# Sample attention: the query row is spread over the partitions by TensorE instead of by a broadcast transfer

## The chip, the cores and the metric

The kernel runs on one core of one Trainium2 chip. The metric is the device time of one execution in microseconds. Three runs of the kernel before gave 1195.88, 1195.98 and 1200.64 us, median 1195.98 us.

## The reference, cut to what matters

A two-layer decoder trunk makes one step for a prompt of 512 positions and for eight samples with one new token each. Layer 0 is attention, layer 1 an mLSTM. The change lies in the attention of the samples: each of the eight has 256 past positions in two pages of a paged cache, and its new token makes position 257. For one sample (b) and one head (h) of 8, with a head size of 128:

```python
q = rope(rmsnorm(q.reshape(B, T, A_HEADS, A_HEAD_DIM), q_g), pos)
k_past = cache_k[j, page_table].reshape(DEC_BATCH, n_pages * PAGE_SIZE, A_HEADS, A_HEAD_DIM)
k_all = jnp.concatenate([k_past, k], axis=1)
s = jnp.einsum('bqhd,bkhd->bhqk', q, k) * scale      # here: 8 samples x 8 heads x 257 scores
p = jax.nn.softmax(s, axis=-1)
o = jnp.einsum('bhqk,bkhd->bqhd', p, v)
return x + (o * jax.nn.silu(g)) @ w_out, k, v
```

All of it is in float32. With 256 past positions the block that the selection could leave out is always kept, so all 257 scores count.

## The kernel before, in words

The program is a row of stages with a barrier of all engines between them: constants, prompt attention with the projections of both groups (`build_attention`), then `build_sample_attention_and_out` (lines 718 to 987), which the change touches, then the mLSTM stages. The stage runs from about 304 to 414 us of the span. No scheduler orders it: each engine has its own list of instructions, written out by hand, and semaphores tie the lists together.

What the stage does, engine by engine:

- **SyncE** issues the transfers (lines 764 to 801). Each sample has two pages of keys and two of values, every page 128 positions on 128 partitions with 1024 numbers each, 512 KB. Keys of samples 0 to 3 are loaded before the stage begins. `load_q(b)` (line 767) reads the sample's query row of 1024 numbers from `q_rows` in HBM and writes it to all 128 partitions of one of two buffers `q_bcast`, again 512 KB. After `score_done` has told of sample b, SyncE issues what may reuse the buffers: keys of sample b+4 or values of sample b, then the query row of sample b+2.
- **ScalarE** issues on its own queue (lines 805 to 809), in this order: the gain of the next norm (`m_gain`), four transfers of 32 KB into `smp` (queries, new keys, new values and gates of the eight samples, one sample on each of 8 partitions), then the prompt's residual rows `x` (2 MB) and the samples' residual rows.
- **VectorE** runs, for each sample b, `score_of(b)` (line 841): it multiplies the keys [128 x 2048] by the query row in place (line 846) and sums over each head (line 847). After it comes `take(b)` (line 850, its instruction is line 858), which adds group b of the output product to `x`. After `take(1)` come the products of query and own key (lines 874 and 875). The order is score 0, take 0, score 1, take 1, own product, score 2, take 2, and so on to score 7; `take(7)` is later.
- **TensorE** runs `out_group(g)` (line 931, matmul line 939): the output product of the prompt, two groups for each of four tiles of 128 rows, eight matmuls of 128x128 by 128x512 each, in one of two banks of `out_ps`. Group g waits until take g-2 has emptied its bank. After groups 0 to 6 it waits for all eight scores (line 947), transposes them (line 949), and runs group 7. Then come the softmax on VectorE and ScalarE, the products with the values (line 968), the samples' own output groups 8 and 9, and the norm of the next layer. The tail of the stage hangs on the transposed scores.

Group 0 and 1 need no take. `take(0)` alone waits for `x` (line 856). The PSUM tiles are `out_ps` (two banks), `sp_ps` (two banks), `os_ps` (one) and `norm_ps_b` (two banks, in `Norm`, line 147); `sp_ps` and `norm_ps_b` are not used before the transposed scores.

Of the kernel before, what the change touches and what calls it, by code (L numbers as in the profile page):

```python
# [10 lines left out]
ALU = mybir.AluOpType  # L11
# [4 lines left out]
P = 128  # L16
D_MODEL, SEQ, DEC, PAST, PAGE = 1024, 512, 8, 256, 128
# [8 lines left out]
NPG = PAST // PAGE  # L26
# [18 lines left out]
def need(eng, sem, value):  # L45

    if isinstance(value, int) and value <= 0:
        return
    eng.wait_ge(sem, value)
# [661 lines left out]
def load_pages(sp, c, cache, dst, b, sem):  # L711

    for g in range(NPG):
        page = sp.value_load(c.pages[0:1, NPG * b + g:NPG * b + g + 1], min_val=0, max_val=cache.shape[0] - 1)
        sp.dma_start(dst[:, g, :], cache[ds(page, 1), :, :].rearrange("a p n -> (a p) n")).then_inc(sem, 16)


def build_sample_attention_and_out(nc, c, io):
# [3 lines left out]
    with ExitStack() as ctx:  # L722
        m = Mem(nc, ctx)
        wo = c.w_out
        x = m.sb("x", [P, TT, D_MODEL])
        smp = m.sb("smp", [DEC, 4, D_MODEL])
        gain = m.sb("m_gain", [P, KT])
        kc = c.k_pages
        vc = m.sb("v_pages", [P, 4, NPG, D_MODEL])
        qb = m.sb("q_bcast", [P, 2, D_MODEL])  # L730
        score = m.sb("score", [P, NPG, DEC, A_HEADS])
        own_prod = smp[:, 1, :]
        own = m.sb("own", [DEC, A_HEADS])
# [10 lines left out]
        nm = Norm(nc, m, c, x, c.hT, gain, [taken] * TT, [2 * (t + 1) for t in range(TT)], "_b",  # L744
                  (gain_in := m.sem("gain_in"), 16))
        out_ps = m.ps("out_ps", [P, 2, 512])
        sp_ps = m.ps("sp_ps", [P, 2, 512])
        o_ps = m.ps("os_ps", [P, 512])
        q_in = [m.sem(f"q_in{j}_b") for j in range(2)]
        (v_in0, v_in1, v_in2, v_in3, score_done, out_done, own_kept, own_back,  # L750
         sc_turned, max_ready, p_exp, p_normed, p_turned, p_taken, at_ready, v_used, os_ready, os_gated, os_turned,
         os_taken, own_pk, own_pb, x1_stored, step, picked, zeroed, x_in, smp_in) = (m.sem(n + "_b") for n in (
# [1 line left out]
             "own_kept", "own_back", "sc_turned", "max_ready", "p_exp", "p_normed", "p_turned", "p_taken",  # L754
             "at_ready", "v_used", "os_ready", "os_gated", "os_turned", "os_taken", "own_pk", "own_pb", "x1_stored",
             "step", "picked", "zeroed", "x_in", "smp_in"))
        k_in, v_in = c.k_in, (v_in0, v_in1, v_in2, v_in3)

        def v_of(b):
            return vc[:, b] if b < 4 else kc[:, b - 4]  # L760
# [2 lines left out]

        @block.sync
        def _(sp):
            def load_q(b):
                sp.dma_start(qb[:, b % 2, :], io.q_rows[b, :].partition_broadcast(P)).then_inc(q_in[b % 2], 16)

            def load_k(b):
                load_pages(sp, c, io.cache_k, kc[:, b % 4], b, k_in[b % 4])  # L770

            def load_v(b):
                load_pages(sp, c, io.cache_v, v_of(b), b, v_in[b % 4])

            load_q(0)
            load_q(1)
            load_v(0)
            load_v(1)
            for b in range(DEC):
                sp.wait_ge(score_done, b + 1)  # L780
                if b < 4:
                    load_k(b + 4)
                else:
                    load_v(b)
                if b + 2 < DEC:
                    load_q(b + 2)
                if b in (2, 3):
                    load_v(b)

            sp.wait_ge(p_normed, 2)  # L790
            sp.dma_start(io.own_cells, own_p[:]).then_inc(own_pk, 16)
            sp.wait_ge(own_pk, 16)
            sp.dma_start(own[:], io.own_cells.rearrange("(b h) a -> b (h a)", b=DEC)).then_inc(own_pb, 16)
            for t in range(NT):
                sp.wait_ge(taken, 2 * (t + 1))
                sp.dma_start(io.x1_p[t * P:(t + 1) * P, :], x[:, t, :]).then_inc(x1_stored, 16)
            for s in range(2):
                load_xm_weights(sp, c, io, 0, s)
            sp.wait_ge(taken, 2 * TT)
            sp.dma_start(io.x1_s, x[0:DEC, NT, :]).then_inc(x1_stored, 16)  # L800
            sp.wait_ge(x1_stored, 16 * TT)
# [33 lines left out]
        def _(dve):  # L835
            chain = Chain(dve, step)
# [4 lines left out]
            def score_of(b):  # L841

                dve.wait_ge(k_in[b % 4], 32 * (b // 4 + 1))
                dve.wait_ge(q_in[b % 2], 16 * (b // 2 + 1))
                k = kc[:, b % 4]
                chain(nc.vector.tensor_tensor(k, k, qb[:, b % 2:b % 2 + 1, :].broadcast_to([P, NPG, D_MODEL]), ALU.mult))
                nc.vector.tensor_reduce(score[:, :, b, :], k.rearrange("p g (h d) -> p g h d", h=A_HEADS), AX_X,
                                        ALU.add).then_inc(score_done, 1)

# [10 lines left out]
            def take_sample():  # L860
# [4 lines left out]
                    chain(nc.vector.tensor_tensor(cols, cols, out_ps[QUADS[j], :, :], ALU.add))  # L865
                nc.vector.tensor_tensor(cols, cols, out_ps[QUADS[3], :, :], ALU.add).then_inc(taken, 2)

            for b in range(DEC):
                score_of(b)
                if b < DEC - 1:  # L870
                    take(b)
                if b == 1:
                    dve.wait_ge(smp_in, 16 * 4)
                    chain(nc.vector.tensor_tensor(own_prod, smp[:, 0, :], smp[:, 1, :], ALU.mult))
                    nc.vector.tensor_reduce(own[:], by_head(own_prod), AX_X, ALU.add).then_inc(own_kept, 1)
# [41 lines left out]
            for j in range(4):  # L917
                last = nc.vector.tensor_tensor(by_quad[:, :, j, :], by_quad[:, :, j, :],
                                               o_ps[QUADS[j], 0:2 * A_DIM].rearrange("p (n d) -> p n d", n=2), ALU.add)
# [10 lines left out]
        @block.tensor  # L930
        def _(pe):
            def out_group(g):
                t, n = divmod(g, 2)
                p = rows(t)
                if g >= 2:
                    pe.wait_ge(taken, min(g - 1, 2 * NT))
                for h in range(A_HEADS):
                    out, sums = (slice(0, P), 1) if t < NT else (QUADS[h % 4], 4)
                    last = nc.tensor.matmul(out_ps[out, g % 2, :], c.oT[:, h, t * P:t * P + p],  # L939
                                            wo[:, h, n * 512:(n + 1) * 512], start=(h < sums), stop=(h >= A_HEADS - sums))  # L940
                last.then_inc(out_done, 1)

            for half in range(2):
                pe.wait_ge(c.w_out_in[half], 16)
            for g in range(2 * NT - 1):
                out_group(g)
            pe.wait_ge(score_done, DEC)
            for g in range(NPG):
                last = nc.tensor.transpose(sp_ps[0:N_ROW, 0, g * P:(g + 1) * P],
                                           score[:, g].rearrange("p b h -> p (b h)"), c.ident[:])  # L950
            last.then_inc(sc_turned, 1)
            out_group(2 * NT - 1)
            pe.wait_ge(zeroed, 2)
            for j in range(4):
                nc.tensor.matmul(o_ps[QUADS[j], :], zero[:], wo[:, 0, 0:512], start=True, stop=True)
            pe.wait_ge(p_normed, 1)
            for g in range(NPG):
                last = nc.tensor.transpose(sp_ps[:, 1, g * N_ROW:(g + 1) * N_ROW], prob[:, g * P:(g + 1) * P],
                                           c.ident[0:N_ROW, 0:N_ROW])
            last.then_inc(p_turned, 1)  # L960

            def values(b):
                pe.wait_ge(v_in[b % 4], 32 * (b // 4 + 1))
                pe.wait_ge(at_ready, b + 1)
                for g in range(NPG):
                    for h in range(A_HEADS):
                        cols = o_ps[QUADS[h % 4], (h // 4) * A_DIM:(h // 4 + 1) * A_DIM]
                        last = nc.tensor.matmul(cols, p_at[:, b % 2, g, h, :], v_of(b)[:, g, h * A_DIM:(h + 1) * A_DIM],
                                                start=False, stop=True, skip_group_check=True)
                last.then_inc(v_used, 1)  # L970

            nm.tensor_turn(pe, 0)
            for b in range(DEC):
                values(b)
                if b in (1, 3, 5):
                    nm.tensor_turn(pe, b // 2 + 1)
            pe.wait_ge(v_used, DEC)
            pe.sem_inc(os_ready, 1)
            pe.wait_ge(os_gated, 1)
            for h in range(A_HEADS):  # L980
                last = nc.tensor.transpose(sp_ps[:, 0, h * DEC:(h + 1) * DEC], o_s[:, h * A_DIM:(h + 1) * A_DIM],
                                           c.ident[0:DEC, 0:DEC])
            last.then_inc(os_turned, 1)
            pe.wait_ge(os_taken, 1)
            out_group(2 * NT)
            out_group(2 * NT + 1)
            nm.tensor_turn(pe, NT)


def load_xm_weights(sp, c, io, h, s, part=0):  # L990

    view = io.m_w_in.rearrange("(k p) n -> p k n", p=P)
    sp.dma_start(c.w_xm[:, s], view[:, :, ds(part * M_WIDTH + h * M_DIM + s * 2 * P, 2 * P)]).then_inc(c.w_xm_in[s], 16)
# [1360 lines left out]
```

## Time and profile before

| | |
|---|---|
| median of three runs | 1195.98 us |
| the profiled execution's own time | 1195.74 us |
| its span, first to last instruction | 1194.0 us |
| TensorE busy | 1090.0 us (91%) |
| VectorE busy | 584.4 us (49%) |
| mean granted clock of TensorE | 0.963 |
| the stage of the change | 304.2 to 414.3 us |
| TensorE busy in it (304.4 to 414.3) | 80.35 us |

The busy share of TensorE is an average over all stages. In the stage of the change TensorE stands still for about 30 of 110 us, so what bounds that stage has to be read there: from the timeline, and from what ended each idle stretch. A record of a float32 matmul is one of two that the profile shows for it: 16 matmuls stand as 32 records.

### The profile page before, as it was taken

The page shows a single profiled execution, that of the slowest core. Times are in us where ns is not written, and L with a number is a line of the kernel's source. Part 1 is how long each engine was busy: PE and PEld are TensorE (multiplying, and loading weights), DVE is VectorE, ACT ScalarE, POOL GpSimd, SP SyncE. Part 2 cuts the span into 40 slices and gives each one's busy share as a digit, 9 for nine tenths or more (in the row PEclk, how much of TensorE's full clock was granted, in tenths as well). Part 3 has the DMA queues.
Part 4 walks back from the last instruction along what each step waited for, and adds up shares of the span by engine and source line. Part 5 has one row for each costly group of instructions (what it writes and reads, how often), then busy time and mean ns, then how long its engine had stood idle before and what let it go on. Part 6 is the DMA issues. An engine that isn't in the chain of part 4 may idle for free. (4 is left out here: it accounts for less than half of the span.)

```text
span 1194.0 us, 14729 instructions
## 1 busy us (share of the span) xinstructions
PE 1090.0 (91%) x4981; PEld 714.9 (60%) x4981; DVE 584.4 (49%) x992; ACT 342.1 (29%) x641; POOL 173.9 (15%) x148
## 2 busy tenths in 40 slices
PE   5899999996796599999599999999999999996998
PEld 3677777774343387777464477346843585444776
DVE  4555555556376455444343653463444444457332
ACT  4334434423001011111245205430333224423210
POOL 5433444311000000000210111010100101010000
PEclk9999999997898799999799999999999999996999
DMA  8222223344676234444329942797249922983221
GB/s 238 71 83 70 67 68 87 89 159 159 235 281 208 70 67 143 143 142 180 110 96 314 352 123 89 238 340 207 89 162 335 285 72 71 326 291 142 71 71 72
DMA packets 140525, 191.59 MB, mean 160 GB/s; under 512 B 28482, under 2 KB 81586, under 8 KB 138902
## 3 DMA queue, kind: packets, MB, share of 16 engines
q1 hardware_dynamic: 112790, 156.25, 40.1%
q0 software_dynamic: 5808, 24.35, 6.2%
q10 hardware_dynamic: 21872, 10.28, 3.1%
q8 instruction: 32, 0.52, 0.2%
q14 instruction: 23, 0.19, 0.0%
HBM read 135.73 MB, written 55.24 MB: 160 GB/s over the span
## 5 line engine op out<-in xcount | busy, mean ns | idle before, releaser
L1814 DVE SCALAR_TENSOR_TENSOR state<-state,s_all,outer 128x1024 f32<-128x1024 f32 x64 | 81.2, 1283 | 107.2 <-DMA state<-in_state_C 82.1
L2003 PE MATMUL tok_ps<-w_og,hT 128*128 128x512 f32 (+1 forms) x320 | 121.5, 598 | 0.0
L1326 PE MATMUL xm_ps<-hT,shared 128*128 128x260 f32 x512 | 118.6, 391 | 1.5 <-PEq L111 1.2
L629 PE MATMUL pj<-w_hi_a,h_hi_a 128*128 128x512 f32 x256 | 107.1, 418 | 5.2 <-POOL w_lo_a L454 5.2
L1326 PEld LDWEIGHTS xm_ps<-hT,shared 128*128 128x128 f32 x512 | 97.7, 193 | 22.5 <-issue 5.5
L1674 ACT ACTIVATE outer<-v_bcast,k_cols 128x512 f32<-128x512 f32 x128 | 81.9, 711 | 86.3 <-DMA v_bcast<-keep_v_rows 84.6
L629 PE MATMUL pj<-w_lo_a,h_hi_a 128*128 128x512 f32 x256 | 101.9, 398 | 0.0
L629 PE MATMUL pj<-w_hi_a,h_lo 128*128 128x512 f32 x256 | 101.5, 397 | 0.0
L454 POOL TENSOR_TENSOR w_lo_a<-w_in,w_hi_a 128x1024 fp32r<-128x1024 f32 x32 | 77.9, 2457 | 90.5 <-ACT w_hi_a L329 51.4
L2003 PEld LDWEIGHTS tok_ps<-w_og,hT 128*128 128x128 f32 (+1 forms) x320 | 48.7, 169 | 70.1 <-issue 63.8
L1937 PE MATMUL col_ps<-hT,shared 128*128 128x260 f32 x384 | 86.7, 384 | 0.0
L1937 PEld LDWEIGHTS col_ps<-hT,shared 128*128 128x128 f32 x384 | 72.0, 190 | 13.2 <-issue 2.6
L939 PE MATMUL out_ps<-w_in,oT 128*128 128x512 f32 (+1 forms) x160 | 65.0, 666 | 7.9 <-DVE x L858 5.6
L629 PEld LDWEIGHTS pj<-w_hi_a,h_hi_a 128*128 128x128 f32 x256 | 48.5, 189 | 19.5 <-POOL w_lo_a L454 7.0
L2033 PE MATMUL tok_ps<-v_m,shared 128*128 128x512 f32 x128 | 59.0, 604 | 0.8 <-DVE og L1838 0.8
L629 PEld LDWEIGHTS pj<-w_hi_a,h_lo 128*128 128x128 f32 x256 | 48.6, 190 | 12.0 <-issue 1.4
L629 PEld LDWEIGHTS pj<-w_lo_a,h_hi_a 128*128 128x128 f32 x256 | 48.4, 189 | 11.6
L2235 PE MATMUL y_ps<-w_hi,g_hi 128*128 128x512 f32 x128 | 51.7, 404 | 2.2 <-DVE g_lo L2192 1.9
L939 PEld LDWEIGHTS out_ps<-w_in,oT 128*128 128x128 f32 (+1 forms) x160 | 26.7, 185 | 44.2 <-issue 37.3
L2235 PE MATMUL y_ps<-w_lo,g_hi 128*128 128x512 f32 x128 | 50.9, 398 | 0.0
L2235 PE MATMUL y_ps<-w_hi,g_lo 128*128 128x512 f32 x128 | 50.8, 397 | 0.0
L339 ACT ACTIVATE raw<-pj,x_r 128x512 f32<-128x512 f32 x32 | 21.4, 686 | 97.6 <-PE pj L629 67.4
(276 smaller groups left out, 1604.1 us busy)
## 6 DMA issues: line engine op xcount, KB each, us to landing
state<-in_state_C SPq DMA_DIRECT2D x64, 512.0 KB, 5.2
out_C_sample<-state SPq DMA_DIRECT2D x64, 512.0 KB, 6.2
w_in<-in_a_w_in SPq DMA_DIRECT2D x64, 256.0 KB, 4.3
shared<-in_m_w_in SPq DMA_DIRECT2D x10, 1024.0 KB, 6.4
k_pages<-in_cache_k SPq DMA_DIRECT2D x16, 512.0 KB, 7.6
w_og<-in_m_w_in POOLq DMA_DIRECT2D x4, 2048.0 KB, 12.7
v_bcast<-keep_v_rows SPq DMA_DIRECT2D x32, 256.0 KB, 6.0
shared<-in_m_w_in POOLq DMA_DIRECT2D x12, 512.0 KB, 5.1
```

The lines of the kernel that those rows point to most:

```text
L339: nc.scalar.activation(raw[:, j, t, :, :].rearrange("p m d -> p (m d)"), pj[:, t % 2, :], ACT.Copy, scale=x_r[:, t:t + 1]).then_inc(raw_re ...
L454: nc.gpsimd.tensor_tensor(w_lo[:, j, k], w[:, j, k], w_hi[:, j, k].bitcast(F32), ALU.subtract).then_inc(w_split, 1)
L629: last = nc.tensor.matmul(pj[:, t % 2, :], a, b[:, j, k, :, :].rearrange("p m d -> p (m d)"), start=(k == 0 and n == 0), stop=(k == KT - 1 ...
L939: last = nc.tensor.matmul(out_ps[out, g % 2, :], c.oT[:, h, t * P:t * P + p], wo[:, h, n * 512:(n + 1) * 512], start=(h < sums), stop=(h > ...
L1326: last = nc.tensor.matmul(xm_ps[:, 2 * (f % 2) + s, 0:HALF], w[:, f // 2, k, (f % 2) * P:(f % 2 + 1) * P], c.hT[:, k, s * HALF:(s + 1) * H ...
L1674: last = nc.scalar.activation(outer[:, g, d, :], vb[:, b % 2, :], ACT.Copy, scale=kc[:, 2 * g + d, b:b + 1])
L1814: nc.vector.scalar_tensor_tensor(out=state[:, k % 4], in0=state[:, k % 4], scalar=s_all[:, 0, ds(h, 1), b], in1=outer[:, g], op0=ALU.mult, ...
L1937: last = nc.tensor.matmul(col_ps[:, u % 4, 0:HALF], wz[:, f % 2, k, :], c.hT[:, k, s * HALF:(s + 1) * HALF], start=(k == 0), stop=(k == KT ...
L2003: last = nc.tensor.matmul(tok_ps[out, u % 2, :], c.hT[:, k, t * P:t * P + p], wg[:, k, :], start=(k < sums), stop=(k >= KT - sums))
L2033: last = nc.tensor.matmul(tok_ps[:, u % 2, :], kd[:, s, d * P:(d + 1) * P], v[:, s, :], start=(s == 0), stop=(s == NT - 1))
L2235: last = nc.tensor.matmul(ps[:, bank(n, t), :], a, b, start=(first_f and f == 0 and k == 0), stop=(last_f and f == HALF_F - 1 and k == 2))
```

## The change

The eight broadcast transfers of query rows and their buffers are gone. The queries are already in `smp`, eight rows on eight partitions. A new tile `one_row` [8 x 8 x 128] holds, for each sample b, a weight of 8 rows by 128 columns that is one in row b and zero elsewhere; VectorE makes it by one copy out of the identity. `spread_q(b)` multiplies it with the eight query rows: two float32 matmuls (8 rows, 128 columns, 512 moving columns each) write the query row of sample b to all 128 partitions, into `sp_ps` for even b and into `norm_ps_b` for odd b. VectorE multiplies the keys by it straight from PSUM. TensorE has `spread_q(0)` and `spread_q(1)` ahead of all output groups, and `spread_q(g+2)` behind group g. The wait of TensorE for the four `smp` transfers moves to the head of the stage. The value loads get one semaphore for each sample instead of one for each of four buffers.

```diff
@@ SyncE
-            def load_q(b):
-                sp.dma_start(qb[:, b % 2, :], io.q_rows[b, :].partition_broadcast(P)).then_inc(q_in[b % 2], 16)
...
-            load_q(0)
-            load_q(1)
             load_v(0)
             load_v(1)
             for b in range(DEC):
...
-                if b + 2 < DEC:
-                    load_q(b + 2)
@@ VectorE
                 dve.wait_ge(k_in[b % 4], 32 * (b // 4 + 1))
-                dve.wait_ge(q_in[b % 2], 16 * (b // 2 + 1))
+                dve.wait_ge(q_ready, b + 1)
                 k = kc[:, b % 4]
-                chain(nc.vector.tensor_tensor(k, k, qb[:, b % 2:b % 2 + 1, :].broadcast_to([P, NPG, D_MODEL]), ALU.mult))
+                q = q_ps[b % 2][:].rearrange("p n d -> p (n d)").unsqueeze(1).broadcast_to([P, NPG, D_MODEL])
+                chain(nc.vector.tensor_tensor(k, k, q, ALU.mult))
...
+            nc.vector.tensor_copy(one_row[:], c.ident[0:DEC, 0:DEC].unsqueeze(2).broadcast_to([DEC, DEC, P])).then_inc(one_ready, 1)
             for b in range(DEC):
                 score_of(b)
@@ TensorE
+            def spread_q(b):
+                if b == 0:
+                    pe.wait_ge(one_ready, 1)
+                    pe.wait_ge(smp_in, 16 * 4)
+                need(pe, score_done, b - 1)
+                for n in range(2):
+                    last = nc.tensor.matmul(q_ps[b % 2][:, n, :], one_row[:, b, :], smp[:, 0, n * 512:(n + 1) * 512],
+                                            start=True, stop=True)
+                last.then_inc(q_ready, 1)
+
+            spread_q(0)
+            spread_q(1)
             for half in range(2):
                 pe.wait_ge(c.w_out_in[half], 16)
             for g in range(2 * NT - 1):
                 out_group(g)
+                if g + 2 < DEC:
+                    spread_q(g + 2)
             pe.wait_ge(score_done, DEC)
```

TensorE's list at the head of the stage, before (`out_ps` takes the output groups, `sp_ps<-ident,score` the transposed scores):

```order
L930 UNCONDITIONAL_BRANCH
L939 MATMUL out_ps<-w_in,oT 128x512 x56
L949 MATMUL sp_ps<-ident,score 64x128 x2
L939 MATMUL out_ps<-w_in,oT 128x512 x8
L955 MATMUL os_ps<-w_in,zero_b 8x512 x4
```

The same place in the changed kernel, up to output group 2, and then its end from group 5 on:

```order
L926 UNCONDITIONAL_BRANCH
L945 MATMUL sp_ps<-smp,one_row 128x512 x2
L945 MATMUL norm_ps_b<-smp,one_row 128x512 x2
L935 MATMUL out_ps<-w_in,oT 128x512 x8
L945 MATMUL sp_ps<-smp,one_row 128x512 x2
L935 MATMUL out_ps<-w_in,oT 128x512 x8
L945 MATMUL norm_ps_b<-smp,one_row 128x512 x2
L935 MATMUL out_ps<-w_in,oT 128x512 x8
...
L935 MATMUL out_ps<-w_in,oT 128x512 x8
L945 MATMUL norm_ps_b<-smp,one_row 128x512 x2
L935 MATMUL out_ps<-w_in,oT 128x512 x8
L959 MATMUL sp_ps<-ident,score 64x128 x2
```

Sixteen matmuls of the full width of 512 columns have come in among the 56 of groups 0 to 6, four of them ahead of the first group, and all of them stand before the transposed scores.

VectorE's list at the same place, before (`k_pages` are the keys of a sample):

```order
L834 UNCONDITIONAL_BRANCH
L846 TENSOR_TENSOR k_pages<-k_pages,q_bcast 128x2048
L847 TENSOR_REDUCE score<-k_pages 128x2x8
L858 TENSOR_TENSOR x<-x,out_ps 128x512
L846 TENSOR_TENSOR k_pages<-k_pages,q_bcast 128x2048
```

And in the changed kernel:

```order
L828 UNCONDITIONAL_BRANCH
L863 COPY one_row<-ident 8x1024
L841 TENSOR_TENSOR k_pages<-k_pages,sp_ps 128x2048
L842 TENSOR_REDUCE score<-k_pages 128x2x8
L853 TENSOR_TENSOR x<-x,out_ps 128x512
L841 TENSOR_TENSOR k_pages<-k_pages,norm_ps_b 128x2048
```

VectorE has one copy more, and its multiplications read the query from PSUM; their order is as it was.

## Rows read from the trace of the kernel before

**Rows 1.** Busy time of the page's engines: us, share of the span, instructions.

```profile
PE 1090.0 (91%) x4981; PEld 714.9 (60%) x4981; DVE 584.4 (49%) x992; ACT 342.1 (29%) x641; POOL 173.9 (15%) x148
```

**Rows 2.** Windows of the stage; us, then each engine, clock and DMA.

```profile
core 0: us, PE busy (x) PEld busy (x) DVE busy (x) ACT busy (x) POOL busy (x), PEclk, DMA share, GB/s
302.40:304.40 2.00, 0.02 (x2) 0.03 (x1) 0.69 (x1) 0.00 (x0) 0.19 (x2) 0.82 0.00 0
304.40:318.40 14.00, 13.97 (x32) 5.97 (x32) 4.58 (x2) 0.00 (x0) 0.31 (x2) 1.00 0.94 307
318.40:324.00 5.60, 0.01 (x1) 0.01 (x1) 0.75 (x2) 0.00 (x0) 0.00 (x0) 0.96 1.03 399
324.00:327.40 3.40, 3.40 (x5) 1.60 (x6) 3.37 (x2) 0.00 (x0) 0.00 (x0) 0.56 0.35 140
327.40:360.10 32.70, 32.68 (x77) 14.15 (x75) 26.23 (x17) 2.30 (x4) 2.76 (x4) 1.00 0.76 273
360.10:369.00 8.90, 0.00 (x0) 0.00 (x0) 8.11 (x5) 0.00 (x0) 0.00 (x0) 0.75 0.71 235
```

**Rows 3.** Who waited for whom, VectorE, 300 to 370 us.

```profile
DVE k_pages L846 <- DMA q_bcast<-keep_q_rows: 12.2, 6, 5.2
DVE x L858 <- DMA x<-in_x_sample: 10.3, 1, 10.3
```

**Rows 4.** Timeline of the stage: start us, us, engine, line, what, idle before.

```profile
304.21 0.86 SPq L767 DMA_DIRECT2D q_bcast<-keep_q_rows  x2
...
304.40 13.97 PE L939 MATMUL out_ps<-w_in,oT 128*128 128x512 f32 x32 [1.98 <-PEq L111]
...
304.66 0.74 ACTq L807 DMA_DIRECT2D smp<-keep_q_rows  x1
...
306.09 0.39 ACTq L807 DMA_DIRECT2D smp<-keep_g_rows  x1
...
308.37 2.29 DVE L846 TENSOR_TENSOR k_pages<-k_pages,q_bcast 128x2048 f32<-128x2048 f32 x1 [5.22 <-DMA q_bcast<-keep_q_rows]
...
323.25 0.69 DVE L858 TENSOR_TENSOR x<-x,out_ps 128x512 f32<-128x512 f32 x1 [10.27 <-DMA x<-in_x_sample]
...
323.99 21.50 PE L939 MATMUL out_ps<-w_in,oT 128*128 128x512 f32 x46 [5.62 <-DVE x L858]
...
328.97 1.21 DVE L874 TENSOR_TENSOR smp<-smp 8x1024 f32<-8x1024 f32 x1
...
362.99 0.68 DVE L858 TENSOR_TENSOR x<-x,out_ps 128x512 f32<-128x512 f32 x1
...
364.37 2.29 DVE L846 TENSOR_TENSOR k_pages<-k_pages,q_bcast 128x2048 f32<-128x2048 f32 x1 [0.70 <-DMA q_bcast<-keep_q_rows]
...
366.69 2.29 DVE L847 TENSOR_REDUCE score<-k_pages 128x16 f32<-128x2048 f32 x1
...
369.04 0.64 PE L949 MATMUL sp_ps<-ident,score 128*64 128x128 f32 x2 [8.96 <-DVE score L847]
...
369.46 9.69 PE L939 MATMUL out_ps<-w_in,oT 128*128 128x512 f32 x16
...
379.08 1.04 PE L955 MATMUL os_ps<-w_in,zero_b 128*8 128x512 f32 x8
...
392.69 1.93 PE L968 MATMUL os_ps<-k_pages,p_at 128*8 128x128 f32 x64 [1.23 <-DVE p_at L898]
...
414.29 1.21 PE L1326 MATMUL xm_ps<-hT,shared 128*128 128x260 f32 x2 [1.21 <-PEq L111]
```

**Rows 5.** DMA queues and issues, 304 to 311 us: packets, MB, share; KB, landing.

```profile
q10 hardware_dynamic: 1087, 0.14, 15.5%
...
m_gain<-in_m_norm ACTq DMA_DIRECT2D x1, 4.0 KB, 9.1
```

**Rows 6.** Line 1200, VectorE with both inputs in SBUF; ns min/median/max.

```profile
L1200 DVE TENSOR_TENSOR w_fold<-w_if,w_blk x3: 684/686/692, 430.1 to 431.3; 128x512 f32<-128x512 f32 x3
```

**Rows 7.** Line 858, VectorE with one input in PSUM; ns min/median/max.

```profile
L858 DVE TENSOR_TENSOR x<-x,out_ps x8: 676/678/689, 323.2 to 379.2; 128x512 f32<-128x512 f32 x8
```

More of the change, by code:

```diff
@@ L729, in build_sample_attention_and_out @@
         vc = m.sb("v_pages", [P, 4, NPG, D_MODEL])
-        qb = m.sb("q_bcast", [P, 2, D_MODEL])
+        one_row = m.sb("one_row", [DEC, DEC, P])
         score = m.sb("score", [P, NPG, DEC, A_HEADS])
@@ L748, in build_sample_attention_and_out @@
         o_ps = m.ps("os_ps", [P, 512])
-        q_in = [m.sem(f"q_in{j}_b") for j in range(2)]
+        q_ready, one_ready = m.sem("q_ready_b"), m.sem("one_ready_b")
+        q_ps = (sp_ps, nm.ps)
         (v_in0, v_in1, v_in2, v_in3, score_done, out_done, own_kept, own_back,
@@ L756, in build_sample_attention_and_out @@
              "step", "picked", "zeroed", "x_in", "smp_in"))
-        k_in, v_in = c.k_in, (v_in0, v_in1, v_in2, v_in3)
+        k_in, v_in = c.k_in, [v_in0, v_in1, v_in2, v_in3] + [m.sem(f'v_in{j}_b') for j in range(4, DEC)]
         def v_of(b):
@@ L772, in load_v @@
             def load_v(b):
-                load_pages(sp, c, io.cache_v, v_of(b), b, v_in[b % 4])
-            load_q(0)
-            load_q(1)
+                load_pages(sp, c, io.cache_v, v_of(b), b, v_in[b])
             load_v(0)
@@ L962, in values @@
             def values(b):
-                pe.wait_ge(v_in[b % 4], 32 * (b // 4 + 1))
+                pe.wait_ge(v_in[b], 32)
                 pe.wait_ge(at_ready, b + 1)
```

## The prediction

> **What bounds the kernel now.** I read the page first, then the windows of the stage, the waits of VectorE, the timeline, and last the transfers. On the page TensorE is busy for 91% of the span [rows 1], so any stage in which it never idles is bound by it. The stage of the change is not such a stage. The windows [rows 2] show TensorE full from 304.4 to 318.4 (output groups 0 and 1), empty for 5.6 us, full again until 360.1 (groups 2 to 6), and empty for 8.9 us more. The two gaps have different causes. The first ends with take 0, which waited 10.27 us for the residual rows `x`; these ended at 323.25 [rows 3, 4]. The second ends at 369.04 with the eighth score of VectorE [rows 4]. Between 323.25 and 368.98 VectorE runs takes and scores in a row, with about 7 us of waiting for query broadcasts: of the 12.2 us that it waited for them in all, 5.2 us fell before the first score, where they cost nothing because `x` came later anyway [rows 3]. So the end of this stage is now set by: `x`, then VectorE's chain with its holes, then the tail behind the transposed scores. The tail runs from 369.04 to 414.29, where the next stage begins [rows 4]. TensorE has 8.96 us in hand at the end of the scores.
>
> The question is therefore which of two engines ends last: VectorE, which gets its waits back, or TensorE, which gets new work.
>
> **The change part by part.**
>
> *Broadcasts removed.* VectorE loses up to 7 us of waiting after 323.25. In the transfer queues 1 MB less stands before `x` (two broadcasts of 512 KB). At the 399 GB/s of the last window before `x` landed [rows 2] that is 2.6 us, so `x` would land near 320.6. If VectorE alone set the end, it would end some 9 to 10 us earlier. That is the gain that is offered, and the rest says who takes it.
>
> *Sixteen matmuls added.* Each spread is two float32 matmuls of 512 columns. Groups 0 and 1 are sixteen matmuls of 512 columns, and they took 13.97 us at the full clock (32 records) [rows 4]; one is 0.87 us, one group 6.98 us. A spread has 8 rows of weights instead of 128, which no row of 512 columns shows. The upper bound is the same price, 13.97 us for the sixteen. The lower bound is from the four small matmuls at 379.08, with weights of 8 columns, one in each quarter of the array: 8 records in 1.04 us [rows 4], 0.13 us each, which would make 32 records cost 4.2 us. Those had four separate targets and ran beside each other; the spread writes all 128 partitions and both of its matmuls read the same 8 partitions, so it is nearest to the full-width row. I take 13.97. All eight spreads stand ahead of the transposed scores and none lies in idle time except as computed below.
>
> The Trainium skill ("TensorE: Matmul & The Clock Gate", Part 3: Packing small matmuls — row/col tiling) says that small matmuls share the array only if they sit in different strips, and that the strip follows from the partitions where the operands start. Both matmuls of a spread start at partition 0. By that rule they do not overlap and the price stays at 13.97 us; no row here shows the case.
>
> *TensorE starts later.* Group 0 began at 304.40. Now `spread_q(0)` stands first and waits for all four `smp` transfers. Nobody waits for these in the trace before, since their first reader runs at 328.97 [rows 4], so I bound their landing. They are issued from 304.66 to 306.48. The broadcast issued at 304.21 was in at 308.37, 4.16 us later; the same from 306.09 gives 310.25. The gain vector, ahead of them in the same queue, took 9.1 us to land [rows 5], thus 313.3. Between the two, the ScalarE queue had moved 0.14 MB by 311 [rows 5], and the four transfers are 0.13 MB. With 1 us until the semaphore is told, I take 312.0, 7.6 us after 304.40. The copy that makes `one_row` has the form of line 874 (8 x 1024, 1.21 us [rows 4]) and is done long before. The removed broadcasts are replaced at once by value pages on the same queue, so I give no discount.
>
> *The clock.* TensorE idles from 302.4 to about 312. After 5.6 us of idling (318.4 to 324.0) the granted clock in the next 3.4 us is 0.56, so 1.2 GHz instead of 2.4 for most of it, at a cost of about 1.7 us [rows 2]. After 8.96 us of idling, group 7 took 9.69 us [rows 4] instead of 6.98, a cost of 2.7. I take 2.4 us for the new start. The skill's page has the same (section "The HAM clock gate"): the slow clock is the default and busy time releases it; the trace agrees, with 0.56 and with 9.69 us.
>
> *What goes on TensorE.* Its wait of 5.62 us for take 0 [rows 4] goes, with the slow clock behind it (1.7 us). Group 0 now ends near 324.8 (312.0, two spreads of 1.75, 2.4 for the clock, 6.98), after `x`. From there TensorE's step is one spread and one group, 8.7 us. VectorE's is take and score, 5.3 us (362.99 to 368.98 less the wait of 0.70 [rows 4]). Before score 2 it also has the own product, 2.4 us (twice the 1.21 of line 874), which makes 7.7. VectorE still fits, with 1 us in hand there; later with 3. So no spread waits for a score, and no group for a take.
>
> *PSUM as an input of VectorE.* 512 elements with one input in PSUM take 678 ns [rows 7], from SBUF alone 686 [rows 6]. I count nothing, for all eight multiplications.
>
> *The sum.* Group 6 ended at 360.1. It moves by 7.6 + 2.4 + 13.97 - 5.6 - 1.7 = +16.7 us, to 376.8. The last score cannot hide behind it: take 6 waits for group 6, and take 6 and score 7 take 5.3 us. The transposed scores come at 382.1 instead of 369.04: **+13.1 us**. TensorE's idle time there shrinks from 8.96 to 5.3 us, so 3.6 us of the 16.7 are absorbed, and VectorE's 7 us are lost in waiting for takes.
>
> *What is late next.* Nothing in the tail can absorb the shift, since it all follows from the transposed scores. The values of sample 7 are issued after score 7 and were needed at 392.69 at the earliest, over 20 us later [rows 4]; that distance stays. Group 7 meets a slow clock again, after 5.3 us of idling: between the 1.7 and the 2.7 of before, so at most 1 us is gained, and I count none. The four extra semaphores are cleared with the rest at the stage's end. All later stages begin 13.1 us later and are untouched.
>
> The profiled execution took 1195.74 us, of which 1194.0 are span. It becomes 1208.8; the median before lies 0.24 higher, so I forecast **1209.1 us**, 1.1% slower.
>
> **The rivals.** A measurement of this kernel tells some 0.5% (6 us) from no change.
>
> 1. *The small matmuls run side by side (not slower).* If the eight-row matmuls cost 0.13 us a record, the spreads cost 4.2 us instead of 13.97, and the sum is 13.1 - 9.8 = +3.3 us: 1199.3, no change. For it speaks only the row at 379.08; against it, that all their operands and targets lie in the same partitions. It decides once the sixteen matmuls cost less than 6.9 us.
>
> 2. *Half price.* If the eight rows need only one of the two passes' time (0.44 us a matmul), +13.1 - 7.0 = +6.1: 1202.1, slower by just 0.5%. An early landing (310.25) and no slow clock would together give a similar figure, 13.1 - 1.75 - 2.4 = +9.0: 1205.
>
> 3. *VectorE gets slower on PSUM.* If the multiplication of 2048 elements cost twice its 2.29 us from two banks, VectorE's step would be 7.6 us, still under 8.7, but with the own product 10, which makes TensorE wait 1.3 us once; with 2.3 us more in the last score: +16.7, 1212.7. Against it speak rows 6 and 7.
>
> 4. *The broadcasts were the bound and TensorE's room holds.* It would need TensorE's +16.7 to fit under its 8.96 us in hand, and VectorE to end near 360: 1196 - 9.5 = 1186.5. The spreads alone, at 13.97, do not fit. It needs rival 1 and an `smp` in by 306 as well.
>
> **How the numbers follow.** Forecast with its own spread (1205 to 1213): 0.76. Rival 1: 0.05. Rival 2 at half price: 0.08. Rival 3 and a slow clock that lasts a few us longer, or a later `smp`: 0.09. Rival 4: 0.02. The 80% range is 1202.5 to 1213: it takes in the early landing, the cheaper clock and nearly all of rival 2 below, and the 313.3 landing with rival 3 above. Slower by over 0.5% (above 1202): 0.90; within: 0.07; faster: 0.03.
>
> **What would show it.** TensorE's first matmul of the stage at about 312 instead of 304.4, waiting for `smp`; 32 new records of some 0.44 us each at the full clock; no gap in TensorE between them and the end of group 6 near 377; VectorE waiting for output groups before every take; the multiplication still 2.29 us; the transposed scores near 382, the next stage near 427. I am wrong if the spreads' records are short, if `smp` is in by 308, or if TensorE shows gaps at the spreads.

## The result: 1.25% slower, and the profile after

The changed kernel takes 1211.5 us in the median of four runs (1207.52 to 1216.95), against 1195.93 us of the kernel before in the same comparison. The ratio is 1.0125, 95% interval 1.0072 to 1.0177. The four runs lie further apart than those of the kernel before; the profiled one took 1214.17 us, with a span of 1212.5.

The page has TensorE 21.3 us busier than before (1111.3 us against the 1090.0 of [rows 1]):

```profile
PE 1111.3 (92%) x5013; PEld 721.4 (59%) x5013; DVE 585.8 (48%) x993; ACT 341.7 (28%) x641; POOL 172.7 (14%) x148
```

The windows of the stage, cut at the same events as those of [rows 2] (us, then each engine, the granted clock, the share of the transfer queues):

```profile
302.70:308.80 6.10, 0.01 (x1) 0.04 (x1) 0.69 (x1) 0.00 (x0) 0.72 (x3) 0.66 0.74 169
308.80:315.90 7.10, 7.10 (x9) 2.47 (x9) 3.21 (x2) 0.00 (x0) 0.00 (x0) 0.50 1.01 393
315.90:321.60 5.70, 5.70 (x8) 2.50 (x8) 1.36 (x1) 0.00 (x0) 0.00 (x0) 0.50 0.59 204
321.60:379.70 58.10, 58.10 (x130) 23.24 (x128) 33.35 (x20) 2.30 (x4) 1.51 (x4) 1.00 0.43 144
379.70:385.00 5.30, 0.04 (x1) 0.00 (x0) 5.17 (x3) 0.00 (x0) 0.00 (x0) 0.83 0.29 94
```

TensorE idles once at the head (6.1 us of it after the stage's first issue), not behind group 1, and is then full for 70.9 us. It idles 5.3 us behind group 6, as forecast. What was not forecast is how long the clock stays down: it is 0.50, 1.2 GHz, for the whole 12.8 us from 308.8 to 321.6, though TensorE does not idle in them.

VectorE's waits, against those of [rows 3]:

```profile
DVE x L853 <- PE out_ps L935: 28.9, 7, 8.7
DVE k_pages L841 <- PE sp_ps L945: 9.2, 1, 9.2
```

The broadcasts (12.2 us) and `x` (10.3 us) have left the list. In their place VectorE waits 28.9 us for output groups, before seven takes. TensorE is the bound now.

The timeline, against [rows 4]. Line 945 is the spread, 935 the output group, 853 the take, 841 the multiplication, 959 the transposed scores:

```profile
302.69 0.40 ACTq L799 DMA_DIRECT2D m_gain<-in_m_norm  x1
...
308.79 3.75 PE L945 MATMUL sp_ps<-smp,one_row 8*128 8x512 f32 x4 [7.90 <-DMA smp<-keep_g_rows]
...
312.34 3.62 PE L945 MATMUL norm_ps_b<-smp,one_row 8*128 8x512 f32 x4
...
315.88 10.02 PE L935 MATMUL out_ps<-w_in,oT 128*128 128x512 f32 x16
...
325.83 1.98 PE L945 MATMUL sp_ps<-smp,one_row 8*128 8x512 f32 x4
325.94 0.69 DVE L853 TENSOR_TENSOR x<-x,out_ps 128x512 f32<-128x512 f32 x1 [8.68 <-PE out_ps L935]
...
334.81 1.98 PE L945 MATMUL norm_ps_b<-smp,one_row 8*128 8x512 f32 x4
...
336.71 7.13 PE L935 MATMUL out_ps<-w_in,oT 128*128 128x512 f32 x16
...
343.78 1.55 PE L945 MATMUL sp_ps<-smp,one_row 8*128 8x512 f32 x3
...
385.04 0.64 PE L959 MATMUL sp_ps<-ident,score 128*64 128x128 f32 x2 [5.30 <-DVE score L842]
...
414.78 6.54 PE L935 MATMUL out_ps<-w_in,oT 128*8 128x512 f32 x32 [0.32 <-DVE oT L920]
...
431.59 8.78 PE L1336 MATMUL xm_ps<-hT,shared 128*128 128x260 f32 x25 [1.24 <-PEq L111]
```

The reader is to see four things. The first spread waits for the last of the four `smp` transfers and starts 6.1 us after ScalarE's first issue (302.69), where group 0 used to start 0.2 us after it. The spreads and group 0 at the slow clock take 3.75, 3.62 and 10.02 us. At the full clock a spread takes 1.90 us (334.81 to 336.71) and a group 7.07 (336.71 to 343.78), a step of 8.97. And the transposed scores come 82.35 us after the stage's first issue (302.69 to 385.04), where it was 64.83 (304.21 to 369.04): +17.5 us. The tail is 1.3 us longer (46.55 against 45.25), because the samples' output groups met the slow clock (6.54 us at 414.78; 5.23 us in the trace before), the later stages take 1.2 us more, and the stage began 1.5 us earlier (302.69 against 304.21). These four make the 18.5 us between the two spans. Only the 17.5 us need the change to explain them. In the twelve profiles of this document the stage begins at 302.4 to 305.9, its tail takes 45.0 to 48.7 us and the later stages 774.7 to 781.4 us. The same output groups took 6.18 and 6.31 us in two kernels without any spread (e4 and e8 below), so the 1.3 us of the tail cannot be put down to this change.

The multiplication of VectorE costs in PSUM what it cost in SBUF (2.27 to 2.29 us before):

```profile
L841 DVE TENSOR_TENSOR k_pages<-k_pages,norm_ps_b x4: 2280/2280/2281, 326.5 to 380.4; 128x2048 f32<-128x2048 f32 x4
```

### The profile page after: what moved, and what is told of

The parts are those of the page before. It is cut to its first block and busy times, and to the rows that moved or that the text cites. A ratio compares the mean times of both kernels' runs of the same rounds, so it can differ in the third digit from the quotient of the medians.

```text
span 1212.5 us, 14787 instructions
## 1 busy us (share of the span) xinstructions
PE 1111.3 (92%) x5013; PEld 721.4 (59%) x5013; DVE 585.8 (48%) x993; ACT 341.7 (28%) x641; POOL 172.7 (14%) x148
## 5 line engine op out<-in xcount | busy, mean ns | idle before, releaser
L1824 DVE SCALAR_TENSOR_TENSOR state<-state,s_all,outer 128x1024 f32<-128x1024 f32 x64 | 81.3, 1283 | 103.4 <-DMA state<-in_state_C 79.2
L2013 PEld LDWEIGHTS tok_ps<-w_og,hT 128*128 128x128 f32 (+1 forms) x320 | 48.7, 169 | 70.1 <-issue 64.6
L935 PE MATMUL out_ps<-w_in,oT 128*128 128x512 f32 (+1 forms) x160 | 68.6, 712 | 0.3 <-DVE oT L920 0.3
L339 ACT ACTIVATE raw<-pj,x_r 128x512 f32<-128x512 f32 x32 | 21.3, 686 | 96.0 <-PE pj L629 65.8
```

Of the source, the lines that this page charges most:

```text
L339: nc.scalar.activation(raw[:, j, t, :, :].rearrange("p m d -> p (m d)"), pj[:, t % 2, :], ACT.Copy, scale=x_r[:, t:t + 1]).then_inc(raw_re ...
L1824: nc.vector.scalar_tensor_tensor(out=state[:, k % 4], in0=state[:, k % 4], scalar=s_all[:, 0, ds(h, 1), b], in1=outer[:, g], op0=ALU.mult, ...
L2013: last = nc.tensor.matmul(tok_ps[out, u % 2, :], c.hT[:, k, t * P:t * P + p], wg[:, k, :], start=(k < sums), stop=(k >= KT - sums))
```

## The experiments

I compare the runs by two numbers: the median time, and in the profile the time from ScalarE's first issue in the stage to the transposed scores, which the clock of later stages doesn't touch. Each profile is one execution and lies up to 3 us from its kernel's median, so the second number rests on one execution each.

| kernel | median us | ratio to before, 95% | first issue to scores, us |
|---|---|---|---|
| before | 1195.93 | | 64.8 |
| changed | 1211.5 | 1.0072 to 1.0177 | 82.4 |
| e1_warm_128rows | 1210.33 | 1.0097 to 1.0163 | 81.3 |
| e2_warm_8rows | 1218.67 | 1.017 to 1.0235 | 87.3 |
| e3_group0_first | 1205.91 | 1.0057 to 1.0121 | 77.8 |
| e4_wait_smp_alone | 1195.75 | 0.9973 to 1.0023 | 66.2 |
| e5_spread_128rows | 1206.04 | 1.0065 to 1.0131 | 77.8 |
| e6_group0_first_128rows | 1200.42 | 1.0015 to 1.0053 | 68.0 |
| e7_spreads_apart | 1202.32 | 1.0041 to 1.0086 | 70.6 |
| e11_spread_64rows | 1212.71 | 1.0113 to 1.0161 | 83.4 |
| e8_q_ahead_of_pages | 1192.04 | 0.9957 to 0.9996 | 62.8 |
| e10_q_ahead_values_later | 1186.58 | 0.992 to 0.9963 | 54.8 |

The kernel before ran beside each set, and each ratio is to it: 1195.39 us beside e1 to e4, 1195.84 beside e5 to e8, 1194.58 beside e10 and e11.

**e1_warm_128rows: is the slow clock a cost of its own?**

```diff
+            for i in range(7):
+                nc.tensor.matmul(out_ps[:, 0, :], c.oT[:, 0, 0:P], wo[:, 0, 0:512], start=True, stop=True)
             spread_q(0)
             spread_q(1)
```

> The changed kernel with seven extra matmuls of full size (128 rows, 512 columns) at the head of TensorE's list, before spread 0, into a bank that group 0 overwrites. In the changed kernel TensorE idles 7.9 us there and then runs at 1.2 GHz until 321.6, through both first spreads and most of group 0, a loss of about 6.4 us. At full clock seven matmuls take 6.1 us, which is the idle time itself. Theory A (the slow clock is a cost of its own, and eight-row matmuls do not lift it) and theory B (any matmuls lift it) both say: the granted clock stays 1.0 through spreads 0 and 1 and group 0, the transposed scores come 5 to 7 us earlier than in the changed kernel, about 1205 to 1207 us. If the slow clock were no cost of its own (theory C, the late landing alone), the time stays at 1211.

Measured: 1210.33 us, hardly less than the changed kernel. Theories A and B as I wrote them were both wrong here. The time is the one that theory C gave, but the run does not speak for C: the clock did not stay up, so its cost was not taken away:

```profile
303.27 7.94 PE L952 MATMUL out_ps<-w_in,oT 128*128 128x512 f32 x14 [1.98 <-PEq L111]
...
311.15 1.98 PE L945 MATMUL sp_ps<-smp,one_row 8*128 8x512 f32 x4
...
312.97 2.58 PE L945 MATMUL norm_ps_b<-smp,one_row 8*128 8x512 f32 x4
...
315.48 9.78 PE L935 MATMUL out_ps<-w_in,oT 128*128 128x512 f32 x16
```

```profile
311.10:313.20 2.10, 2.10 (x6) 1.03 (x6) 0.00 (x0) 0.00 (x0) 0.00 (x0) 1.00 1.01 417
313.20:321.00 7.80, 7.80 (x11) 2.79 (x10) 4.58 (x2) 0.00 (x0) 0.00 (x0) 0.56 0.64 251
```

It was at 1.00 when the first spread ended, and in the stretch that begins with the second it was 0.56, with TensorE full throughout. What had run before the fall was the first spread and part of the second, which took 2.58 us. So here the clock did more than fail to rise with eight-row matmuls; it fell while they ran.

**e2_warm_8rows: the same with eight rows**

```diff
+                nc.tensor.matmul(out_ps[:, 0, :], c.oT[0:DEC, 0, 0:P], wo[0:DEC, 0, 0:512], start=True, stop=True)
```

> The same as e1_warm_128rows, but the seven extra matmuls have 8 rows instead of 128 (the spread's own shape, 128 columns of weights, 512 moving columns). Theory A (the chip does not count eight-row matmuls as work that lifts the clock): the granted clock is 0.5 through the extra matmuls, through spreads 0 and 1 and into group 0, and as the extra ones then take twice as long (12 us), the start of the spreads moves to about 6 us later than in the changed kernel: 1215 to 1218 us. Theory B (any matmuls do): like e1_warm_128rows, 1205 to 1207 us with a clock of 1.0.

Measured: 1218.67 us, theory A, a little above its 1215 to 1218. Through 19 us of unbroken eight-row matmuls the clock is 0.50, and in the first half of group 0, which follows them, it is 0.57:

```profile
304.70:316.80 12.10, 12.06 (x14) 4.81 (x15) 0.58 (x1) 0.00 (x0) 0.58 (x3) 0.50 0.90 301
316.80:323.80 7.00, 7.00 (x10) 2.35 (x8) 3.22 (x2) 0.00 (x0) 0.00 (x0) 0.50 0.26 106
323.80:328.00 4.20, 4.20 (x7) 1.90 (x7) 1.35 (x1) 0.00 (x0) 0.00 (x0) 0.57 0.13 33
```

The theory that any matmuls raise the clock (B) is out: in e1, where the seven extra matmuls had 128 rows, the clock was 1.00 behind them.

**e3_group0_first: cover the late landing**

```diff
-            spread_q(0)
-            spread_q(1)
...
+            out_group(0)
+            spread_q(0)
+            spread_q(1)
+            for g in range(1, 2 * NT - 1):
+                out_group(g)
+                for b in {1: (2,), 2: (3,), 3: (4, 5), 4: (6,), 5: (7,), 6: ()}[g]:
+                    spread_q(b)
```

> The changed kernel with group 0 ahead of spreads 0 and 1 (then group 1, spread 2, group 2, spread 3, group 3, spreads 4 and 5, group 4, spread 6, group 5, spread 7, group 6). Group 0 covers the landing of smp and keeps the clock up. If the late start and the slow clock explain what stands beyond the price of the spreads, TensorE runs without a gap from the head of the stage: 7 groups of 7.07 and 8 spreads of 1.9 us, 64.7 us, then 5.3 us of take 6 and score 7; the transposed scores come about 70 us after the stage's start against 64.8 in the kernel before and 82.4 in the changed one: 1200 to 1203 us. The rival, that the spreads cost more than their own time (waits for scores, VectorE behind), says 1206 or more with gaps of TensorE at the spreads.

Measured: 1205.91 us, more than the 1200 to 1203 of the forecast. TensorE had no gap, so the rival's reason is not it either. The clock fell after both pairs of spreads in a row:

```profile
320.50:325.30 4.80, 4.80 (x7) 2.19 (x7) 4.80 (x3) 0.00 (x0) 0.00 (x0) 0.50 0.12 33
...
351.60:356.00 4.40, 4.40 (x8) 1.95 (x8) 3.08 (x2) 0.00 (x0) 0.00 (x0) 0.65 0.49 187
```

```profile
320.50 9.63 PE L935 MATMUL out_ps<-w_in,oT 128*128 128x512 f32 x16
...
351.64 8.83 PE L935 MATMUL out_ps<-w_in,oT 128*128 128x512 f32 x16
```

Groups 1 and 4 stand behind the two pairs and took 9.63 and 8.83 us; the groups behind single spreads took 7.13, as in the changed kernel. (In this profile group 0, too, met the slow clock, and took 9.98 us: the clock was 0.50 already before the stage, from 302 to 306. This execution took 1208.8 us, 2.9 more than the median.)

**e4_wait_smp_alone: the late start alone**

```diff
+            pe.wait_ge(smp_in, 16 * 4)
             for half in range(2):
                 pe.wait_ge(c.w_out_in[half], 16)
             for g in range(2 * NT - 1):
```

> The kernel before (broadcasts kept) with one wait more: TensorE waits for the four smp transfers before group 0. It is the late start alone, without spreads. In the kernel before TensorE has 5.6 us of idling behind group 1 and 9 us behind group 6, and VectorE sets the end. Theory: the late start (6 to 8 us) and its slow clock go into these two gaps; group 0 ends before the residual rows have landed, and the time is 1196 to 1198 us. Rival (the late start counts in full whatever stands behind it): 1202 us or more.

Measured: 1195.75 us, no change. Group 0 began 8.3 us after the first issue (304.34), and the 7 groups then ran in one piece:

```profile
312.68 32.81 PE L939 MATMUL out_ps<-w_in,oT 128*128 128x512 f32 x72 [10.13 <-DMA smp<-keep_g_rows]
...
370.53 0.63 PE L950 MATMUL sp_ps<-ident,score 128*64 128x128 f32 x2 [7.88 <-DVE score L847]
```

(The row ends where the view was cut; the groups run on to 362.65.) 7.9 us of idling were still left before the scores. The late start by itself costs nothing in the median, and 1.4 us to the scores in this profile; in the changed kernel it costs because the spreads have used up the two gaps.

**e5_spread_128rows: the same spreads on all rows**

```diff
-        one_row = m.sb("one_row", [DEC, DEC, P])
+        one_row = m.sb("one_row", [P, DEC, P])
+        q_all = (c.shared[0][:, 3 * 512:4 * 512], c.shared[1][:, 0:512])
...
-                    last = nc.tensor.matmul(q_ps[b % 2][:, n, :], one_row[:, b, :], smp[:, 0, n * 512:(n + 1) * 512],
+                    last = nc.tensor.matmul(q_ps[b % 2][:, n, :], one_row[:, b, :], q_all[n],
```

> The changed kernel, its order kept, but each spread multiplies 128 rows instead of 8: the weights are zero in rows 8 to 127 and the moving rows there are finite leftovers of the prompt attention. Time per matmul is the same. Two transfers of 16 KB more stand in the smp queue, so TensorE starts up to 1 us later. In the changed kernel the clock was 1.2 GHz from before the first spread until 321.6, and in e1_warm_128rows it fell at the first pair of spreads although TensorE had not idled. Theory A (few rows do not keep the clock up): with 128 rows the clock rises during the first pair of spreads at the latest with the first matmuls of group 0, group 0 takes 7 to 8 us instead of 10.0, and the time is 3 to 5 us below the changed kernel, 1205 to 1208 us. Theory D (the clock's timing here has to do with the wait or the order, or zero weights count as no work): as the changed kernel, group 0 near 10 us, 1210 to 1213 us.

Measured: 1206.04 us, theory A. The start was even later (311.26, 8.6 us after the first issue), and the stage is 4.5 us shorter. By the medians alone this is not settled, since the intervals of the two ratios overlap; e3 against e6 below differ in the same thing, and theirs do not. The clock rose during the pair of spreads:

```profile
311.30:315.00 3.70, 3.70 (x5) 1.63 (x6) 0.00 (x0) 0.00 (x0) 0.00 (x0) 0.50 1.03 422
315.00:323.50 8.50, 8.50 (x21) 3.73 (x20) 4.58 (x2) 0.00 (x0) 0.00 (x0) 1.00 0.46 167
```

```profile
316.64 7.03 PE L938 MATMUL out_ps<-w_in,oT 128*128 128x512 f32 x16
...
323.51 1.88 PE L948 MATMUL sp_ps<-shared,one_row 128*128 128x512 f32 x4
...
332.09 1.88 PE L948 MATMUL norm_ps_b<-shared,one_row 128*128 128x512 f32 x4
```

There is a second effect, which I had not looked for. A step of spread and group is 8.58 us here (323.51 to 332.09) and 8.97 in the changed kernel. The spread has the same two matmuls of 512 columns; the 0.39 us are spent where TensorE goes from eight rows to 128 and back. The weight loads show how. With 128 rows (e5), the first weights of a spread are loaded from 331.67 on, while the group before it still runs, and its matmuls begin at 332.09:

```profile
331.67 0.19 PEld L948 LDWEIGHTS norm_ps_b<-shared,one_row 128*128 128x128 f32 x1 [0.24 <-issue]
```

In the changed kernel the load begins only with the spread itself (334.81), and the same happens on the way back to the group (336.71):

```profile
334.80 0.29 PEld L945 LDWEIGHTS norm_ps_b<-smp,one_row 8*128 8x128 f32 x2 [0.76 <-issue]
...
336.71 0.30 PEld L935 LDWEIGHTS out_ps<-w_in,oT 128*128 128x128 f32 x2 [0.76 <-issue]
```

A single load takes 0.18 to 0.19 us. Two of them, no longer hidden behind matmuls, are the 0.39 us of a step within 0.02.

**e6_group0_first_128rows: both cures**

The edit is that of e3 and that of e5 together.

> e3_group0_first with the 128-row spreads of e5_spread_128rows. In e3 the clock fell at both pairs of spreads in a row (group 1 took 9.6 us, group 4 8.8 instead of 7.1). Theory A: neither fall is there, both groups take 7.1 us, and the time is 4 to 5 us below e3: 1200 to 1202 us. Theory D: as e3, 1205 to 1206 us.

Measured: 1200.42 us. TensorE runs from the head of the stage to the end of group 6 at 2.4 GHz:

```profile
304.30:322.00 17.70, 17.45 (x40) 7.62 (x41) 6.43 (x5) 0.00 (x0) 0.57 (x2) 1.00 0.85 275
322.00:366.00 44.00, 44.00 (x104) 19.57 (x103) 31.98 (x19) 2.30 (x4) 1.51 (x4) 1.00 0.54 185
```

What is left, 68.0 us against 64.8, is the price of the matmuls alone. The order of the matmuls is that of e3 (1205.91 us), only the rows of the spreads differ, and the intervals of the two ratios do not overlap. It is still slower than the kernel before (ratio 1.0034, 1.0015 to 1.0053).

**e7_spreads_apart: eight rows, never two spreads in a row**

```diff
+                    if h == A_HEADS // 2 and between is not None:
+                        spread_q(between)
...
+                out_group(g, between={1: 1, 5: 6}.get(g))
+                b = (0, 2, 3, 4, 5, 7, None)[g]
```

> The changed kernel with its 8-row spreads, but never two in a row: group 0, spread 0, group 1 with spread 1 in its middle, spread 2, group 2, spread 3, and so on; spread 6 stands in the middle of group 5, spread 7 behind it. Theory A: single spreads between groups did not lower the clock in any trace so far, so it stays up, as in e6: 1200 to 1202 us. Rival: eight-row matmuls lower the clock by their share of the time wherever they stand, or VectorE now waits for spreads: 1205 us or more.

Measured: 1202.32 us, 0.3 us above the forecast. The clock stayed up all the way:

```profile
302.60:367.70 65.10, 65.09 (x144) 25.81 (x144) 38.48 (x23) 2.30 (x4) 2.06 (x6) 1.00 0.60 205
```

The stage is 2.7 us longer than in e6, as seven to eight pairs of switches, 0.39 us a pair, make it. The rival's first half (the clock falls by their share wherever they stand) is out. Its second half happened and cost nothing: behind the first score VectorE waited for a spread twice, 1.3 us each, and TensorE, the bound, had no gap.

**e11_spread_64rows: how many rows?**

The edit is e5 with 64 rows in place of 128.

> e5_spread_128rows with spreads of 64 rows instead of 128 (zero weights in rows 8 to 63). It asks where between 8 and 128 rows the clock is kept up, and where the 0.4 us for each switch between spread and group comes from (a step of spread and group took 8.97 us with 8 rows, 8.58 with 128). If only a full array counts: group 0 near 10 us and a clock of 0.5 into it, 1210 us. If half the rows are enough: as e5, group 0 near 7 us, 1206 us. Step of 8.58 if the switch is free at 64 rows, 8.97 if any part of the array costs it.

Measured: 1212.71 us, above the 1210 of the first theory: as with eight rows, in the clock and in the step (328.42 to 337.39, 8.97 us):

```profile
312.20:319.30 7.10, 7.05 (x8) 2.50 (x8) 3.15 (x2) 0.00 (x0) 0.00 (x0) 0.50 0.93 374
319.30:323.00 3.70, 3.70 (x6) 1.59 (x6) 1.43 (x1) 0.00 (x0) 0.00 (x0) 0.50 0.12 27
```

```profile
328.42 1.98 PE L948 MATMUL sp_ps<-shared,one_row 64*128 64x512 f32 x4
...
337.39 1.98 PE L948 MATMUL norm_ps_b<-shared,one_row 64*128 64x512 f32 x4
```

**e8_q_ahead_of_pages: the waits removed another way**

```diff
                 sp.wait_ge(score_done, b + 1)
+                if b + 2 < DEC:
+                    load_q(b + 2)
                 if b < 4:
                     load_k(b + 4)
                 else:
                     load_v(b)
-                if b + 2 < DEC:
-                    load_q(b + 2)
```

> The kernel before, with one change of order on SyncE: behind each score the broadcast of the next query row is issued ahead of the page loads instead of behind them. It takes the waits away that the studied change was after, without work on TensorE. Theory: VectorE's 7 us of waiting for broadcasts after the residual rows have landed go to 0 to 3, the transposed scores come 4 to 7 us earlier, 1189 to 1192 us. Rival: the wait is the landing time of 512 KB itself (5 us, as long as a score and a take), not the place in the queue, and the time stays within 2 us of the kernel before.

Measured: 1192.04 us, ratio 0.9976. The waits of VectorE for broadcasts behind `x` are gone; the one left is before the first score, and takes now wait for groups:

```profile
DVE x L858 <- DMA x<-in_x_sample: 10.8, 1, 10.8
...
DVE k_pages L846 <- DMA q_bcast<-keep_q_rows: 5.0, 1, 5.0
DVE x L858 <- PE out_ps L939: 4.9, 3, 1.7
```

So a good part of the wait was the place in the queue. How much of the 7 us this run cannot say, because VectorE now waits 1.6 to 1.7 us before each of its last three takes, and a late broadcast could hide there; in e10, where it has no such wait, 3.0 us of waiting for broadcasts come back. The stage gained 2.0 us and not 7, because TensorE, held up 5.9 us by `x`, became the bound.

**e10_q_ahead_values_later: that, and `x` sooner**

```diff
-            load_v(0)
-            load_v(1)
...
-                if b in (2, 3):
+                if b < 4:
                     load_v(b)
```

> e8_q_ahead_of_pages (the kernel before with broadcasts issued ahead of page loads) and the values of samples 0 and 1 loaded only behind scores 0 and 1, so that 2 MB less stand in the transfer queues before the residual rows. In e8 VectorE no longer waits for broadcasts, and what sets the end is TensorE: it idles 5.9 us until the residual rows land, then runs groups 2 to 6. Theory: the residual rows land some 4 to 5 us earlier, TensorE's gap behind group 1 closes to 0 to 1 us with the slow clock behind it, the transposed scores come 5 to 7 us earlier than in e8: 1184 to 1188 us. Rival: the key loads behind score 0 (2 x 512 KB) and the values now collide with the broadcasts that VectorE waits for, and the gain is eaten: 1191 us or more.

Measured: 1186.58 us, ratio 0.9941 (0.992 to 0.9963), the fastest of all. The wait for `x` ended 13.4 us after the first issue (304.55) instead of 19.0, and TensorE runs from the head of the stage without a gap until 6.1 us before the scores (its row ends where the view was cut; the groups run on to 353.27):

```profile
304.73 40.82 PE L937 MATMUL out_ps<-w_in,oT 128*128 128x512 f32 x94 [1.98 <-PEq L111]
...
317.93 0.69 DVE L856 TENSOR_TENSOR x<-x,out_ps 128x512 f32<-128x512 f32 x1 [3.50 <-DMA x<-in_x_sample]
...
343.21 2.29 DVE L844 TENSOR_TENSOR k_pages<-k_pages,q_bcast 128x2048 f32<-128x2048 f32 x1 [1.76 <-DMA q_bcast<-keep_q_rows]
...
359.39 0.64 PE L947 MATMUL sp_ps<-ident,score 128*64 128x128 f32 x2 [6.12 <-DVE score L845]
```

VectorE sets the end again, with 3 us of waiting for broadcasts left in it (1.76 at 343.21, 1.19 at 349.61), and TensorE has 6.1 us in hand.

## Why the prediction was right, and where it was not

The direction and the mechanism held: VectorE gave its waits back, TensorE took more work than it had room for, and the end moved to TensorE. 1209.1 us were forecast and 1211.5 measured, inside the range. That the two lie so close is in part luck: one term was too large by 1.7 us where two were too small by 6.1 together, and the profiled execution, at 1214.17 us, lies above the range's upper end. In the profiled run, the scores came 17.5 us later instead of 13.1; the terms of the sum show where.

- **TensorE starts later**: forecast 7.6 us, measured 5.9. The forecast put the landing at 7.8 us after the first issue; it was 6.1, and 8.3 with the broadcasts in the queues (e4). Whether the missing broadcasts are the reason stays open: e5 and e11 have no broadcasts either, but two more transfers of 16 KB, and their landing took 8.6 and 8.0 us. The 1 us that the forecast gave the semaphore stands in no run.
- **The clock**: forecast 2.4 us, measured 6.2 (spreads 0 and 1 and group 0 took 17.0 us from 308.79 to 325.83; at the full clock they are 10.9). This is the term that failed. I took it from idling alone. The runs show that spreads on part of the rows leave the clock where idling leaves it: e2 against e1, e11 against e5. A slow clock that lasts longer was in the prediction only beside rival 3, at a chance of 0.09 for the two together with a later landing. The Trainium skill ("TensorE: Matmul & The Clock Gate", section "The HAM clock gate") says that the clock follows how busy TensorE has been, and the prediction said that the trace agrees. For matmuls of 8 and of 64 rows it does not: busy by the profile at 0.50 (e2) and falling from 1.00 to 0.56 (e1). The measurement decides.
- **Sixteen matmuls**: forecast 13.97 us, measured 16.3 (8 spreads of 1.90 and 7 groups of 7.07 are 64.7, the 7 groups before without their gap and its slow clock 48.4). The columns were priced rightly: with 128 rows a step is 1.71 us longer than a group alone (8.58 against the 6.87 between takes in e8), near the 1.75. The excess is the 0.39 us that each spread and its group pay for the two switches, seven to eight times; the forecast had this term at nothing, because no row before shows matmuls of few rows among full ones of 512 columns.
- **What goes**: the 5.6 us and 1.7 us of TensorE's old gap are gone, as forecast. The sum is 5.9 + 6.2 + 16.3 - 5.6 - 1.7 = +21.1 us at the end of group 6 (21.2 in the profile: 302.69 to 379.74, against 304.2 to 360.1), where the forecast had 16.7.
- **The end**: TensorE idles 5.30 us instead of 8.96; 3.7 us absorbed, forecast 3.6.
- **VectorE**: no gap of TensorE at any spread, waits for every take, the multiplication unchanged. All as forecast. The tail did not absorb anything; it grew by 1.3 us by the clock, which, as said above, kernels without spreads show too.

The rivals. That small matmuls run side by side (1) or at half price (2) is refuted by the 1.90 us of a spread; the rule of the Trainium skill ("TensorE: Matmul & The Clock Gate", Part 3: Packing small matmuls — row/col tiling) that they share the array only in different strips fits that. A slower VectorE on PSUM (3) is refuted by the 2.28 us. That TensorE's room holds (4) is not so here. e10 shows what it would have taken: no new work on TensorE.

What stays open: the runs show that a change in the number of rows keeps the next weights from being loaded ahead, but not why; nor do they say what makes the clock differ between 64 and 128 rows, or why the `smp` transfers landed when they did.

## What to carry to other kernels

Before you move a transfer's work to an engine, ask whether the transfer is slow or only late in its queue: one swapped issue took 3.8 us off the kernel before (1192.04 us beside 1195.84), and with loads deferred that nobody needed yet it was 8.0 us (1186.58 beside 1194.58), while the matmuls made it 1211.5. Add up what the new work and its late start cost before you count on an engine's idle time: 9 us in one place and 6 in another did not hold 14 us of matmuls and a start 6 us later. Price a matmul on few rows by its columns, and then look at what it does to the clock and to its neighbours: keep it single between full ones, or give it all the rows.

## What the runs showed of the hardware that I had not expected

- Float32 matmuls of 8 or 64 rows with 128 columns of weights keep TensorE busy in the profile and yet leave it at 1.2 GHz (0.50 through 19 us of 8 rows in e2, and through both first spreads of 64 rows in e11). Two spreads in a row, 3.6 us at the full clock, were followed by a fall of the clock (e1, e3). Single spreads of 1.9 us between full groups were not (e7). With 128 rows, 120 of them zero weights, the clock rose and stayed (e5, e6).
- A spread of 8 or 64 rows and the group behind it take 0.39 us more than one of 128 rows (8.97 against 8.58 us), since at each change of rows a weight load of 0.18 to 0.19 us is no longer hidden behind the matmul before it.
- The gain vector at the head of ScalarE's queue landed in 9.1 us beside two 512 KB broadcasts of the other queue [rows 5], issued at the same moment (7.6 to 8.1 us in e4, e8 and e10), and in 2.2 us in the changed kernel (2.2 to 3.5 us in its seven variants). There the first large transfer of the other queue is also issued 0.9 us later, and no run tells the two causes apart:

```profile
m_gain<-in_m_norm ACTq DMA_DIRECT2D x1, 4.0 KB, 2.2
```
